# Hybrid decoder trunk on one core: the first half's transposes moved ahead of the second half's outputs, output weights in sixteen transfers, another job order

## What was changed

The job order is another one. The first half's transposes (G0) stand before the second half's outputs (Y1), and ScalarE stores both of their banks, where VectorE stored the second. The first half's group norm starts earlier in the order, and its last two operations are shared: heads 0 to 7 on GpSimd, 8 to 15 on VectorE. The two loads of output weights become eight each. In the FFN's first products, the high and the low part of the weights change places for every second tile.

```diff
-        order = """V0:2 M0:0 N0:1 V1:3 M1:2 N1:0 V2:1
-                   W0.1:3 H0.1:2 V3:0 W1.1:1 W0.2:3 V4:2 H0.2:0 Q0.0:1 V5:3 W0.3:2 H1.1:0 H0.3:1 V6:3 W1.2:2 V7:0
-                   H1.2:1 W0.4:3 Q0.1:2 H0.4:0 B2:1 W1.3:3 W0.5:2 H1.3:0 H0.5:1 Z0:3 Z1:2 H0.6:0
-                   X0:1 Q1.0:3 B0:2 U0:0 B1:1 B3:3 W1.4:2 Q1.1:0 S0:1 Q2.1:3 H1.4:2 X1:0 W1.5:1 H1.5:3 U1:2
-                   Q2.0:0 H1.6:1 S1:3 Y0:2 X2:0 Q3.0:1 U2:3 Q3.1:2 S2:0 X3:2 U3:3 Y1:0 G0:1 G1:1"""
+        order = """V0:2 V1:0 M0:1 N0:3 M1:2 Q0.1:0 V2:1 N1:3 W0.1:2 H0.1:1 V3:0 W0.2:3 H0.2:2 V4:1 W0.3:0 H0.3:3
+                   V5:2 W0.4:1 H0.4:0 W1.1:3 H1.1:2 Z0:1 Z1:0 V6:3 W1.2:2 V7:1 W0.5:0 Q0.0:3 B2:2 Q1.1:1 H0.5:0
+                   B1:3 X0:2 H1.2:1 H0.6:0 B3:3 W1.3:2 B0:1 U0:0 H1.3:3 Q1.0:2 S0:1 W1.4:0 H1.4:3 X1:2 Q2.0:1
+                   U1:0 W1.5:3 H1.5:2 Y0:1 Q2.1:0 S1:3 Q3.0:2 H1.6:1 X2:0 Q3.1:3 U2:2 S2:1 X3:2 U3:3 G0:1 Y1:0 G1:1"""
...
-        stores = {j: "ad" if j[0] in "XUG" else "a" if j[0] in "VBY" or j[0] == "H" and j[2] < LEVELS else "d" for j in jobs}
+        stores = {j: "ad" if j[0] in "XU" or j == ("G", 1, 0) else "a" if j[0] in "VBYG" or j[0] == "H" and j[2] < LEVELS else "d" for j in jobs}
...
-        gn_after = {number["Y", 0, 0]: (0,), number["S", 2, 0]: (1, 2)}
-        gn_square_after = number["U", 2, 0]
+        gn_after = {number["Y", 0, 0]: (0,), number["U", 2, 0]: (1,), number["S", 2, 0]: (2,)}
+        gn_square_after = number["Y", 0, 0]
...
-                sp.dma_start(wo2 if c else slot(0), rstream[8 + c]).then_inc(s_wo[c], 16)
+                for q in range(8):
+                    qs = slice(q * 512, (q + 1) * 512)
+                    sp.dma_start((wo2 if c else slot(0))[:, qs], rstream[8 + c, :, qs]).then_inc(s_wo[c], 16)
...
-            link(nc.gpsimd.tensor_tensor(y0f, y0f, gtok[:, 0, :], ALU.mult))
+            nc.gpsimd.tensor_tensor(y0f, y0f, gtok[:, 0, :], ALU.mult).then_inc(s_gg0, 1)
+            pool.wait_ge(s_gg0, 1)
             pool.wait_ge(s_gr0, 1)
-            link(nc.gpsimd.tensor_tensor(y0, y0, gsd0.unsqueeze(2).to_broadcast([P, NH, HN]), ALU.mult))
-            nc.gpsimd.tensor_tensor(y0f, y0f, vtok_r[:, 0, :], ALU.add).then_inc(s_yg[0], 1)
+            link(nc.gpsimd.tensor_tensor(y0[:, 0:8], y0[:, 0:8], gsd0[:, 0:8].unsqueeze(2).to_broadcast([P, 8, HN]), ALU.mult))
+            nc.gpsimd.tensor_tensor(y0f[:, 0:512], y0f[:, 0:512], vtok_r[:, 0, 0:512], ALU.add).then_inc(s_yg[0], 1)
...
-                        act_f(ygT[:, 0:4, c * P:(c + 1) * P], jbank(j, 0).rearrange("p (k s) -> p k s", k=4),
-                              ACT.Copy).then_inc(s_ygT, 1)
+                        for half in range(2 - c):
+                            act_f(ygT[:, 4 * half:4 * half + 4, c * P:(c + 1) * P],
+                                  jbank(j, half).rearrange("p (k s) -> p k s", k=4), ACT.Copy).then_inc(s_ygT, 1)
...
                     rsqrt(gvar, gsd0, gsum, s_gr0)
+                    v.wait_ge(s_gr0, 1)
+                    v.wait_ge(s_gg0, 1)
+                    yf = y.rearrange("p h v -> p (h v)")
+                    link(V.tensor_tensor(y[:, 8:16], y[:, 8:16], gsd0[:, 8:16].unsqueeze(2).to_broadcast([P, 8, HN]), ALU.mult))
+                    v.wait_ge(s_cb, 2)
+                    V.tensor_tensor(yf[:, 512:1024], yf[:, 512:1024], vtok_r[:, 0, 512:1024], ALU.add).then_inc(s_yg[0], 1)
...
-                elif kind == "G":
+                elif j == ("G", 1, 0):
                     V.tensor_copy(ygT[:, 4:8, c * P:(c + 1) * P],
                                   jbank(j, 1).rearrange("p (k s) -> p k s", k=4)).then_inc(s_ygT, 1)
...
-                pe.wait_ge(s_wo[c], 16)
+                pe.wait_ge(s_wo[c], 128)
...
-                    pe.wait_ge(s_yg[c], 1)
+                    pe.wait_ge(s_yg[c], 2 - c)
...
-                    M(bank, w[0][:, k, i, :], uT2[1][:, k, :, :].rearrange("p x t -> p (x t)"), start=(k == 0),
-                      stop=False, skip_group_check=True)
-                    ins = M(bank[:, 0:T], w[1][:, k, i, :], uT2[1][:, k, 0, :], start=False, stop=(k == KT - 1),
-                            skip_group_check=True)
+                    for part in ((0, 1), (1, 0))[k % 2]:
+                        ins = M(bank[:, 0:(2 - part) * T], w[part][:, k, i, :],
+                                uT2[1][:, k, 0:2 - part, :].rearrange("p x t -> p (x t)"),
+                                start=(k == 0 and part == 0), stop=(k == KT - 1), skip_group_check=True)
```

More of the change, by code:

```diff
@@ L350, in build @@
         s_gr0 = sem("first_group_reciprocal_root_ready")
+        s_gg0 = sem("first_group_gated")
         s_gv = sem("group_variance_ready")
@@ L1829, in _ @@
                 elif kind == "B":
-                    if c == 0:
+                    if j == next(i for i in jobs if i[0] == "B"):
                         pe.wait_ge(s_BKh, 1)
@@ L1840, in _ @@
                 elif kind == "Q":
-                    if (c, n) == (0, 0):
+                    if j == next(i for i in jobs if i[0] == "Q"):
                         pe.wait_ge(s_AR, 3)
```

## The program it belongs to

```python
D_MODEL = 1024; SEQ = 256; RWKV_HEAD = 64; RWKV_HEADS = 16; D_FF = 2816

def rwkv7_time_mix(h, mu, wr, wk, wv, wo, ...):
    ...
    def step(S, inp):
        r_t, d_t, k_t, v_t, aa_t, bb_t = inp
        sa = jnp.einsum('bhvk,bhk->bhv', S, aa_t)
        S = S * d_t[:, :, None, :] + sa[..., :, None] * bb_t[..., None, :] \
            + v_t[..., :, None] * k_t[..., None, :]
        y = jnp.einsum('bhvk,bhk->bhv', S, r_t)
        return S, y
    _, y = lax.scan(step, S0, xs)
    ...
    mean = jnp.mean(y, axis=-1, keepdims=True)
    var = jnp.mean(jnp.square(y - mean), axis=-1, keepdims=True)
    y = ((y - mean) * lax.rsqrt(var + RWKV_GN_EPS)).reshape(B, T, D)
    y = y * gn_w.astype(f32) + gn_b.astype(f32)
    ...
    y = y + bonus.reshape(B, T, D)
    return ((y.astype(h.dtype) * g) @ wo).astype(h.dtype)

def swiglu(x, w1, w3, w2):
    return (jax.nn.silu(x @ w1) * (x @ w3)) @ w2

def reference(x, ...):
    h = x
    # layer 0
    h = h + rwkv7_time_mix(rmsnorm(h, norm_mix[0]), ...)
    h = h + swiglu(rmsnorm(h, norm_ffn[0]), f_w1[0], f_w3[0], f_w2[0])
    # layer 1
    h = h + retention_mix(rmsnorm(h, norm_mix[1]), ...)
    h = h + moe_swiglu(rmsnorm(h, norm_ffn[1]), ...)
    return rmsnorm(h, norm_final)
```

## Where the time went without the edit

| | before |
|---|---|
| median of 3 runs | 1617.15 us (1614.93 to 1619.01) |
| the profiled execution | 1615.3 us, span 1613.5 us |
| PE busy | 1569.5 us, 97% of the span |
| DVE busy | 1236.0 us, 77% |
| ACT busy | 972.0 us, 60% |
| POOL busy | 63.8 us, 4% |

### One profiled run, no edit

The page is one execution under the profiler, slowest core; times in us unless marked ns, Lnnn a source line. Parts: engine busy times, 40 slices in busy tenths (PEclk is TensorE's granted clock), DMA queues, the critical chain, the costliest instruction groups (busy, mean ns, idle before and its releaser), DMA issues.

```text
span 1613.5 us, 24797 instructions
## 1 busy us (share of the span) xinstructions
PE 1569.5 (97%) x9627; PEld 1305.0 (81%) x9627; DVE 1236.0 (77%) x984; ACT 972.0 (60%) x813; POOL 63.8 (4%) x33
## 2 busy tenths in 40 slices
PE   7999879999999999999999999999999999999997
PEld 6778837888898888888888888888888888888886
DVE  6592537775484446889888898888888988988995
ACT  1522225554433455777777777777777777777774
POOL 0041500000000000020000000000000000000100
PEclk9998989999999999999999999999999999999999
DMA  9121128966454525799999999999999999999991
GB/s 310 59 87 55 55 81 330 372 234 213 153 209 168 198 105 196 284 418 414 375 404 367 376 407 370 364 407 360 378 391 368 383 394 357 395 400 354 416 389 73
DMA packets 76571, 470.74 MB, mean 292 GB/s; under 512 B 7636, under 2 KB 8020, under 8 KB 24660
## 3 DMA queue, kind: packets, MB, share of 16 engines
q1 hardware_dynamic: 65844, 442.13, 70.9%
q10 hardware_dynamic: 9504, 23.37, 3.9%
q0 software_dynamic: 1152, 4.19, 0.6%
HBM read 450.27 MB, written 19.40 MB: 291 GB/s over the span
## 4 chain that ended last, share of the span: by engine, by line
PE 94%; DVE 3%; ACT 1%; issue 1%; DMA 0%; DVEq 0%; SPq 0%; ACTq 0%
PE ps L1624 91%; PE ps L2183 2%; PE ps L2175 0%; DMA h<-x 0%; PE ps L1643 0%; DVE mem L1129 0%; ACT mem L753 0%; DVE mem L1137 0%; DVE mem L1126 0%; PE ps L1834 0%; DVE workr L1038 0%; PE ps L2112 0%; ACT work L868 0%; DVE work L1358 0%; DVE h L1598 0%
## 5 line engine op out<-in xcount | busy, mean ns | idle before, releaser
L1624 PE MATMUL ps<-pairs_r,workr 128*128 128x512 f32 x2856 | 661.6, 390 | 0.6 <-DVE workr L1366 0.6
L1624 PEld LDWEIGHTS ps<-pairs_r,workr 128*128 128x128 f32 x2856 | 534.9, 188 | 111.9 <-issue 1.1
L1624 PE MATMUL ps<-workr 128*128 128x512 f32 x2024 | 483.6, 393 | 0.0
L1624 PEld LDWEIGHTS ps<-workr 128*128 128x128 f32 x2024 | 375.6, 188 | 77.2 <-DVE workr L1593 0.4
L1530 DVE TENSOR_TENSOR workr<-ring,workr 128x2048 fp32r<-128x2048 f32 x167 | 380.8, 2289 | 53.2 <-ACT workr L950 52.9
L1530 DVE TENSOR_TENSOR pairs_r<-ring,pairs_r 128x2048 fp32r<-128x2048 f32 x165 | 373.7, 2288 | 17.7 <-ACT pairs_r L950 15.7
L950 ACT ACTIVATE pairs_r<-ring 128x2048 fp32r<-128x2048 f32 x165 | 316.6, 1920 | 108.8 <-PE ps L1624 107.4
L950 ACT ACTIVATE workr<-ring 128x2048 fp32r<-128x2048 f32 x167 | 319.2, 1917 | 42.6 <-PE ps L1624 38.1
L1075 DVE TENSOR_TENSOR pairs_r<-ring,pairs_r 128x2048 fp32r<-128x2048 f32 x68 | 155.8, 2291 | 109.8 <-ACT pairs_r L715 108.8
L1624 PE MATMUL ps<-mem 64*64 64x64 f32 (+7 forms) x3064 | 206.5, 269 | 25.4 <-DVE mem L1253 11.1
L1624 PEld LDWEIGHTS ps<-mem 64*64 64x64 f32 (+3 forms) x3064 | 161.8, 155 | 67.5 <-issue 38.1
(11 more groups left out here) (235 smaller groups left out, 612.7 us busy)
## 6 DMA issues: line engine op xcount, KB each, us to landing
ring<-mstream SPq DMA_DIRECT2D x336, 1024.0 KB, 7.0
ring<-pstream SPq DMA_DIRECT2D x65, 1024.0 KB, 4.9
mem<-rstream SPq DMA_DIRECT2D x27, 512.0 KB, 8.1
sent<-work ACTq DMA_DIRECT2D x6, 1024.0 KB, 5.7
back<-work ACTq DMA_DIRECT2D x6, 1024.0 KB, 9.9
mem<-rstream SPq DMA_DIRECT2D x2, 2048.0 KB, 8.7
work<-sent ACTq DMA_DIRECT2D x7, 512.0 KB, 7.8
back<-work ACTq DMA_DIRECT2D x7, 512.0 KB, 8.7
```

What stands on the lines that cost most here:

```text
L1624: ins = nc.tensor.matmul(*args, **kw)
```

## Expected

From about 250 us TensorE is busy nearly without a gap, so earlier savings shift the end one for one. 1617.15 - 13.3 (hand-over) - 2.5 (job order) = 1601.4 us, 8 times in 10 between 1595 and 1608.

## Measured

New time over old: 0.9881, so faster.

The changed kernel takes 1597.89 us (median of 4 runs, 1594.38 to 1598.9), against 1616.04 us for the kernel before in the same series: 18.15 us less, ratio 0.9881 with a 95% interval of 0.986 to 0.9903.

The account below looks back on a forecast made before the run.

Parts of the forecast that it names:

- The step on ScalarE: Hand-over from core to output projection: both copy halves on ScalarE end the 11.07 us wait; 13.3 us with the slow passes.
- The slow passes: The 28 product passes behind that wait take 12.25 us in place of 14.44 us, so 2.2 us more come back.
- its term: RWKV core: a second V job ahead of M0, where TensorE waited 3.1 us; 2.5 us net of new gaps.
- The cost that the forecast saw: RWKV core: VectorE's new share of the first group norm delays the last X store by about 1.4 us.
- The FFN's swap: FFN's first products: swapped weight parts keep the number of loads and columns, so the time changes by nothing.
- The feared way to the other side: FFN: consecutive 256-column products bare their weight loads, 16 us over 176 groups; with the order's 2.5 us lost, 1620 us.
- The sixteen transfers: Loads of the output weights: they land long before their use, so they change the time by nothing.

## Review

### Why the prediction was right, and where its steps were not

The forecast was 1601.4 us, between 1595 and 1608, 15.8 us less than before; measured were 1597.9 us, 18.15 us less.

**The main cause.** The 18.15 us come mostly from one wait: TensorE stood 11.07 us between the first half's transposes and the products that read them, because VectorE made the copy of their second bank only after the 10.3 us of group norm of the second half, which stood ahead of it in VectorE's program. The change put those transposes ahead of the second half's outputs in the one list that orders all engines, so the copy comes ahead of the group norm whoever makes it. With that one swap in the kernel before, and VectorE still copying, the kernel took 1604.8 us against 1615.5 us: 10.7 of the 18 us.

**The step on ScalarE failed.** The prediction held that with both banks on ScalarE the wait had no reason left. With ScalarE copying and the order as it was, the kernel took 1611.6 us, 3.9 us less, and TensorE still waited 6.75 us: ScalarE's copies stood behind its own root of the group norm, which waited for VectorE's variance. The Trainium skill says, on the page "TensorE: Matmul & The Clock Gate" under "Architectural detail: the array is 16× 32×32, not 1× 128×128", that ScalarE and VectorE are strict FIFO. The traces agree: each engine copied at its place in its program, VectorE at 216.10 us in the kernel before and ScalarE at 212.14 us with the copies moved to it, though the banks were full at 205.8 and 206.5 us. The size of the step was right all the same, by luck as far as this reason goes, because the swap was in the same change: from the end of the core to the second half's transposes 25.33 us became 12.01 us, 13.3 us less, as forecast.

**The slow passes came back, as forecast.** Behind the pause TensorE's granted clock was 0.50 of full speed for 4.36 us, 1.2 GHz, and the 28 passes took 14.3 us; without the pause it stayed at 2.4 GHz and they took 12.0 us. The same page of the Trainium skill, in "Part 1: The HAM clock gate (the "warmup" mystery)", says that throttled is the default and that activity releases the clock; the rows agree: 0.50 just behind the pause, 1.00 in the passes that follow.

**The job order brought more than its term.** Forecast were 2.5 us: a wait of 3.1 us for VectorE, filled by a second V job, less new gaps. That step held. TensorE made the V job in the 3.11 us in which it had stood idle, and from the start of that wait to the end of the core its idle time fell from 12.1 to 9.5 us, 2.6 us. But the same stretch became 4.7 us shorter (109.15 to 104.42 us), since TensorE's busy time fell too, from 97.0 to 94.9 us. The forecast had no term for it. The mean granted clock rose from 0.94 to 0.97, an estimated 13 us at half the clock before and 6 us after, which is enough for these 2.1 us. How much of it the order brings, and how much is the single execution, is not shown: behind the same wait of 3.1 us one execution ran at the full clock and another, the same up to there, at half of it. With the old order and the old steps of the group norm put back in the changed kernel, the path to the second half's transposes was 5.35 us longer, 1.6 us of it at the lower clock behind a new wait, and the time 1602.2 us against 1597.9.

The cost that the forecast saw was put too low: VectorE's share of the first group norm, which holds up its copy of the last X job, took 2.1 us (0.69 and 1.41 us) where 1.4 us were expected. The wait for that copy grew from 0.41 to 1.57 us.

**The FFN's swap was not nothing.** The prediction took it for free, since loads and columns stay the same. The 656 products took 116.14 us in three kernels without it and 114.50 or 114.51 us in three with it: 1.6 us less. Alone, its time (1612.4 us) was not clear of the noise. The feared way to the other side, 802 ns for four products with bared weight loads in place of 710 and so 16 us more, did not come: four products took 708 ns before and 698 ns after (116.14 and 114.50 us over 656).

**The sixteen transfers** were rightly counted as nothing on the path: in the changed kernel no wait of TensorE ends on them. They were not tried by themselves.

**What the first group norm's changes are for.** With the swap alone the transposes waited 2.71 us for GpSimd's last operation of the first group norm. In the changed kernel they come right behind the job ahead of them. With the norm shared between VectorE and GpSimd, but the old order and the old steps, that wait was gone too, but the job ahead of the transposes waited 2.59 us for VectorE. So in the old order the sharing moves the wait to an earlier job. In the changed kernel that job waits 1.57 us; what shortens it, the earlier steps or the new order, was not taken apart.

### What to carry to other kernels

When a wait ends on a copy that stands behind other work in its engine's program, move the job that it belongs to in the order before looking for another engine: the other engine's program has the same order, and may hold a wait on the first. Price a gap of TensorE with the slower clock behind it as well, by the rows of the passes that follow it. When a stretch is compared before and after, let the window hold the wait that the change fills: work that moved into the wait, out of the window, looks like work that became faster. And before a change in busy time is put down to an order, look at the granted clock of several executions.

### What the runs showed of the hardware that was not expected

Two engines that finished one tile together took turns. The timeline of the changed kernel, the last operations of the first group norm, and GpSimd's two operations on the whole tile in the kernel before:

```profile
195.29 0.69 DVE L1213 TENSOR_TENSOR mem<-mem,small 128x512 f32<-128x512 f32 x1
195.40 1.48 POOL L651 TENSOR_TENSOR mem<-mem,small 128x512 f32<-128x512 f32 x1 [6.21 <-DVE small L1032]
...
196.02 1.41 DVE L1215 TENSOR_TENSOR mem<-mem 128x512 f32<-128x512 f32 x1
196.97 1.59 POOL L652 TENSOR_TENSOR mem<-mem 128x512 f32<-128x512 f32 x1
```
```profile
200.05 1.90 POOL L648 TENSOR_TENSOR mem<-mem,small 128x1024 f32<-128x1024 f32 x1 [1.36 <-DVE small L1028]
202.03 2.35 POOL L649 TENSOR_TENSOR mem<-mem 128x1024 f32<-128x1024 f32 x1
```

VectorE's addition of 512 columns took 1.41 us beside GpSimd, where one of 1024 columns takes 1.22 us alone (L1192). GpSimd needed 3.07 us for the two operations on half the columns, against 4.25 us for all of them in the kernel before (1.90 and 2.35 us), so halving its work saved 1.2 us and not 2.1. VectorE's multiplication, which began first, was not slowed (0.69 us). Each operation that began second ended about its own length behind the end of the other engine's: GpSimd's multiplication 0.90 us behind VectorE's (half of 1.90 is 0.95), VectorE's addition 0.55 us behind that (its multiplication of the same width took 0.69), GpSimd's addition 1.13 us behind that (half of 2.35 is 1.18). Starts and ends on GpSimd are rough, and no run put the operations apart, so that they wait for one another is read from these rows and not tested. The Trainium skill says on the page "GPSIMD Engine Reference", under "1. Specifications", that GpSimd shares its SBUF interfaces with VectorE and that they contend with VectorE's instructions that have two inputs in SBUF; both of VectorE's here have two, and the trace agrees.

And the order of long and short products matters by itself: 512 and 256 columns in turn took 116.14 us, the same products as long, short, short, long 114.50 us, each in three kernels. What makes the difference is not shown.
